# One block of records for the later modulation sums, and three weight loads moved ahead of rotary shuffles and an exchange of maxima

### Which function is being tuned?

```python
mod = jax.nn.silu(c) @ ada_w[layer] + ada_b[layer]
shift1, scale1, gate1, shift2, scale2, gate2 = jnp.split(mod[:, None, :], 6, axis=-1)
h = rmsnorm(x, norm1_w[layer]) * (1 + scale1) + shift1
gq, gk, gv, gr, g_lr, aq, ak, av, merge_a, merge_b = jnp.split(h @ w_in[layer], split_at, axis=-1)
...  # gated linear attention (4 heads) -> y_gla
y_attn = dilated_attention(aq, ak, av, positions) @ w_attn_branch[layer]   # rotary on q and k, 3 groups x 4 heads
mixed = jax.nn.sigmoid(merge_a) * y_gla + jax.nn.sigmoid(merge_b) * y_attn
x = x + gate1 * (mixed @ w_out[layer])
h2 = rmsnorm(x, norm2_w[layer]) * (1 + scale2) + shift2
hidden = causal_conv_ffn_hidden(h2, w_up[layer], conv_w[layer], conv_b[layer])
x = x + gate2 * (hidden @ w_down[layer])
return rmsnorm(x, final_norm_w)
```

### What was edited?

The sums over `ada_acc` are no longer issued in groups of six records between the steps of a product tile (`ada_part`), but as one block ahead of that tile (`ada_block`); the bank of the product tile is taken after the block. On SyncE the load of unit 6 (the first `qk` unit of the second pair) is issued ahead of shuffle 0; the loads of units 9 and 10 (`lr` and the first `gqk`) ahead of shuffle 3, the exchange and shuffle 4; the load of unit 11 (the first `gv`) ahead of shuffle 5. The order of the shuffles and the exchange among themselves stays as it was.

```diff
             for q in range(N_RAW):
                 what, n = RAW[q]
-                if what == "w" and n in (UNIT[("gqk", 0, 0)], UNIT[("gv", 1, 0)]):
-                    exchange(0 if n == UNIT[("gqk", 0, 0)] else 1)
-                if what == "w" and 6 <= n < 12:
+                if what == "w" and n in (7, 8):
                     shuffle(n - 6)
+                if what == "w" and n == UNIT[("gv", 1, 0)]:
+                    exchange(1)
                 if q > 3:
                     load(q)
+                if what == "w" and n == 6:
+                    shuffle(0)
+                if what == "w" and n == UNIT[("gqk", 0, 0)]:
+                    shuffle(3)
+                    exchange(0)
+                    shuffle(4)
+                if what == "w" and n == UNIT[("gv", 0, 0)]:
+                    shuffle(5)
...
-                ada = WITH_ADA.get((UNITS[n], t))
-                if ada is not None:
-                    take(i - 1)
-                    pe.wait_ge(raw_used, RAW_AT[("ada", KT * (ada + 1) - 1)] + 1)
+                if (UNITS[n], t) in WITH_ADA:
+                    ada_block(WITH_ADA[UNITS[n], t])
                 dst = take(i)
...
                         last = three(dst[:, :], w, tuple(v[:, k, :] for v in src), k == 0, k == nk - 1)
-                        if ada is not None and k < nk - 1:
-                            ada_part(ada, k)
                 last.then_inc(acc_ready, 1)
 
-            def ada_part(r, k):
-
-                dst = bank[TILE[("ada", r)] % 2]
-                for j in range(3 * k, min(3 * k + 3, 2 * KT)):
+            def ada_block(r):
+
+                dst = take(TILE[("ada", r)])
+                pe.wait_ge(raw_used, RAW_AT[("ada", KT * (r + 1) - 1)] + 1)
+                for j in range(2 * KT):
                     last = pe.matmul(dst[:, j:j + 1], ada_acc[:, j * P:(j + 1) * P], ones[:, 0:1],
                                      start=(j == 0), stop=True, skip_group_check=True)
-                    if j == 2 * KT - 1:
-                        last.then_inc(acc_ready, 1)
+                last.then_inc(acc_ready, 1)
```

### What did one profiled run look like?

One profiled execution on the slowest core, in us unless ns is written; L12 is line 12 of the kernel. 1 busy time (PEld: TensorE's weight loads), 2 busy tenths in 40 slices (PEclk: granted clock), 3 DMA queues, 4 the chain that ended last, 5 costly groups with the idle time before them and its releaser, 6 DMA issues.

```text
span 926.8 us, 11681 instructions
## 1 busy us (share of the span) xinstructions
PE 899.6 (97%) x4581; PEld 767.6 (83%) x4581; DVE 493.3 (53%) x568; ACT 369.0 (40%) x459; POOL 36.1 (4%) x33
## 2 busy tenths in 40 slices
PE   3999999999999999999999999999999999999996
PEld 3998788989898888887888888888888888888885
DVE  5877875637372737451444667555555555522223
ACT  6442216593533446252223334333333334322235
POOL 0010000000000000000022110000000000000003
PEclk9899999999999999999999999999999999999998
DMA  9965726214351434353233341333333332232202
GB/s 324 347 186 155 195 41 195 65 46 159 114 182 46 160 113 140 133 184 110 71 136 118 112 134 46 92 91 91 91 107 110 99 91 91 105 113 100 91 0 92
DMA packets 117101, 112.91 MB, mean 122 GB/s; under 512 B 7380, under 2 KB 107094, under 8 KB 114631
## 3 DMA queue, kind: packets, MB, share of 16 engines
q1 hardware_dynamic: 116343, 110.21, 38.0%
q10 hardware_dynamic: 720, 2.16, 0.7%
HBM read 104.80 MB, written 4.21 MB: 118 GB/s over the span
## 4 chain that ended last, share of the span: by engine, by line
PE 88%; SPq 3%; ACT 3%; DVE 3%; DMA 2%; issue 1%; DVEq 0%; ACTq 0%
PE bank L1700 25%; PE bank L1702 24%; PE bank L1701 24%; SPq L492 2%; PE bank L2020 1%; DMA raw<-in_w_in_dram 1%; PE bank L2174 1%; PE bank L1921 1%; PE bank L1820 1%; PE bank L1949 1%; DVE w_lo L1154 1%; PE bank L1916 1%; PE bank L2025 1%; PE bank L1815 1%; PE bank L1792 1%
## 5 line engine op out<-in xcount | busy, mean ns | idle before, releaser
L1700 PE MATMUL bank<-h_hi,w_hi 128*128 128x512 f32 x672 | 265.1, 395 | 1.6 <-DVE w_lo L1154 0.8
L1702 PE MATMUL bank<-h_hi,w_lo 128*128 128x512 f32 x672 | 261.7, 389 | 0.0
L1701 PE MATMUL bank<-h_lo,w_hi 128*128 128x512 f32 x672 | 261.6, 389 | 0.0
L1700 PEld LDWEIGHTS bank<-h_hi,w_hi 128*128 128x128 f32 x672 | 126.2, 188 | 28.2 <-issue 2.8
L1702 PEld LDWEIGHTS bank<-h_hi,w_lo 128*128 128x128 f32 x672 | 126.1, 188 | 26.4
L1701 PEld LDWEIGHTS bank<-h_lo,w_hi 128*128 128x128 f32 x672 | 126.3, 188 | 25.3 <-issue 0.2
L1154 DVE TENSOR_TENSOR w_lo<-raw,w_hi 128x2048 fp32r<-128x2048 f32 (+2 forms) x46 | 85.6, 1872 | 86.9 <-ACT w_hi L646 86.9
L1161 DVE TENSOR_TENSOR w_lo<-raw,w_hi 128x2048 fp32r<-128x2048 f32 x31 | 71.1, 2293 | 86.3 <-ACT w_hi L654 86.3
L1654 DVE SCALAR_TENSOR_TENSOR conv<-bank,vecs,conv 128x511 f32<-128x511 f32 x88 | 65.7, 748 | 65.8 <-ACT conv L1046 60.3
L646 ACT ACTIVATE w_hi<-raw 128x2048 fp32r<-128x2048 f32 (+2 forms) x44 | 71.7, 1642 | 50.2 <-DMA raw<-in_w_in_dram 50.1
L654 ACT ACTIVATE w_hi<-raw 128x2048 fp32r<-128x2048 f32 x31 | 59.1, 1906 | 69.3 <-PE bank L1702 69.3
(11 more groups left out here) (270 smaller groups left out, 1251.0 us busy)
## 6 DMA issues: line engine op xcount, KB each, us to landing
raw<-in_w_up_dram SPq DMA_DIRECT2D x44, 512.0 KB, 4.9
raw<-in_w_in_dram SPq DMA_DIRECT2D x19, 1024.0 KB, 5.2
raw<-in_ada_w_dram SPq DMA_DIRECT2D x16, 1024.0 KB, 5.4
raw<-in_w_down_dram SPq DMA_DIRECT2D x22, 512.0 KB, 3.6
raw<-in_w_in_dram SPq DMA_DIRECT2D x20, 512.0 KB, 5.2
ada_in<-in_ada_w_dram SPq DMA_DIRECT2D x16, 512.0 KB, 9.8
raw<-in_w_gla_branch_dram SPq DMA_DIRECT2D x4, 1024.0 KB, 5.1
raw<-in_w_out_dram SPq DMA_DIRECT2D x4, 1024.0 KB, 5.0
```

The source lines that it names most:

```text
L1700: pe.matmul(out_ap, wh, xh, start=first, stop=False, skip_group_check=True)
L1701: pe.matmul(out_ap, wh, xl, start=False, stop=False, skip_group_check=True)
L1702: return pe.matmul(out_ap, wl, xh, start=False, stop=last, skip_group_check=True)
```

### How long did it take before?

| | before |
|---|---|
| median of 3 runs | 927.73 us (926.24 to 928.46) |
| the profiled execution's own time | 928.56 us |
| its span in the trace | 926.8 us |
| TensorE (PE) busy | 899.6 us, 97% |
| TensorE weight loads (PEld) busy | 767.6 us, 83% |
| VectorE (DVE) busy | 493.3 us, 53% |
| ScalarE (ACT) busy | 369.0 us, 40% |
| TensorE's share of the chain that ended last | 88% |
| SyncE's queue (SPq), DMA in that chain | 3%, 2% |

### What did the forecast say?

TensorE was taken to bound the changed stages; 0.2 us from the blocks, 1.0 us from the covered eviction wait and 1.2 us from both weight stalls sum to 2.4 us, giving 925.4 us, range 923.8 to 927.4 us.

### Did it help?

The edit hardly moved the run time (+0.32%).

| | before | after |
|---|---|---|
| median | 926.94 us, 20 runs (925.67 to 928.52) | 930.11 us, 20 runs (926.30 to 933.53) |
| ratio | | 1.0032, 95% interval 1.0021 to 1.0042 |
| traced execution, own time and span | 928.56 us, 926.8 us | 926.30 us, 924.5 us |
| mean granted TensorE clock, mean of the runs | 0.9931 (35 runs of the experiments) | 0.9881 (20 runs) |

The kernel became 0.32% slower, and its runs now spread over 7 us where they spread over 3. The traced execution of the changed kernel is the shortest of its 20, and the traced one of the kernel before (928.56 us) is as long as its longest, so the two traces, read alone, say that the change gained 2.3 us. The trace after says what the change does in its best run; the loss has to be found in what differs from run to run.

The account below looks back on a forecast made before the run.

Parts of the forecast that it names:

- TensorE bounds the changed stages: Where the change acts, TensorE is busy 899.6 of 926.8 us; transfers, shuffles and vector work are hidden behind it.
- A block of 32 records takes about 3.5 us and saves 0.1 us on the scattered groups: At each modulation tile, a block takes about 3.5 us against 3.64 us in groups: 0.1 us saved per tile, 0.2 in all.
- The wait for an eviction ahead of the second tile is covered by the block, 1.0 us: At the second modulation tile, the block covers the 0.8 us wait for ScalarE and some 0.2 us of drain and restart.
- The load moved ahead of the first shuffle removes the stall of its unit: At unit 6, 1.4 us of lead exceed the weight stall; both weight stalls go, 1.2 us together with restarts.
- The load moved ahead of the exchange removes the other stall: Ahead of the exchange, the load gains far more lead; both weight stalls go, 1.2 us together with restarts.
- The strongest way to the other side: Shuffle transfers held up or scores delayed, and block weight loads at 0.19 us each: about 930.5 us; slower given 0.08.

### Why was the prediction wrong?

The main cause: putting 32 modulation records with one streamed column each into one block of 3.5 us made TensorE's granted clock fall from 2.4 to 1.2 GHz, behind the block or already within it, for 3.4 or 6.8 us at a time, while the kernel is bound by TensorE. The change made the kernel 0.32% slower, 930.11 us against 926.94 us (ratio 1.0032, interval 1.0021 to 1.0042). With the same blocks streaming 128 columns instead of one, in the same 3.49 us, the kernel took 926.34 us, no slower than before (ratio 0.9993, 0.9984 to 1.0002).

The prediction was 925.4 us, the sum of three gains on TensorE and no loss. Step by step:

- **TensorE bounds the changed stages.** Right: in the traces taken without the new blocks and with them it is busy for all of these stages but for waits of about a microsecond.
- **A block of 32 records takes about 3.5 us and saves 0.1 us on the scattered groups.** Right in the size at the full clock: 3.50 us in the changed kernel's trace, and where the clock stayed up a tile with its block took about 0.2 us less than with its groups (9.03 us against 9.23 us at the second tile). The step that failed is what it took for granted, that the clock stays where it was. Scattered, at most 0.6 us of these records had stood between two products, and in the trace before the clock stayed at 1.00 around both tiles. In a trace with the blocks alone (span 930.9 us) the clock fell 2.6 and 2.1 us after the blocks had begun; the second block then took 4.74 us, and the product records behind it started every 0.43 us instead of 0.23 us.
- **The wait for an eviction ahead of the second tile is covered by the block, 1.0 us.** Right: that wait of 0.8 us is absent from the trace after. From the last product ahead of the second tile to the first product of the next unit it took 9.27 us after and 10.40 us before, 1.1 us less with the block's own saving.
- **The load moved ahead of the first shuffle removes the stall of its unit.** Wrong. The load went out 2.4 us earlier (85.98 us instead of 88.40 us, of which 1.0 us is an earlier start of that execution), but the shuffle behind it landed later, and the rotary of another unit, which reuses the shuffle's buffer and stands ahead of the split on VectorE, waited 1.90 us for it. TensorE's stall there was 0.81 to 1.06 us in the four traces with the new order of the loads, and 0.34 and 0.88 us in the two with the old, so it varies by itself, and the new order did not remove it. The prediction asked only whether the scores would need the shuffle, and overlooked that the rotary writes into its buffer.
- **The load moved ahead of the exchange removes the other stall.** In the trace after, that stall of 0.45 us is gone. It was also absent from a trace with the old order, so little of it can be counted as a gain. With the loads moved alone the kernel took 927.72 us (ratio 1.0006, 0.9997 to 1.0014): together the moved loads are worth nothing that can be measured, where 1.2 us had been forecast.
- **The strongest way to the other side was slow weight loads in the block or a held-up transfer, 930.5 us.** The time came close to that by coincidence, for another reason. The weight loads kept their pace at the full clock: 32 records took 3.50 us.

The sizes fit together. Up to the same later product, a fall of 3.4 us behind the second block cost 1.6 us (10.64 us against 9.03 us without a fall) and one of 6.8 us cost 3.2 us (12.27 us), so two of the longer kind cost about 6.5 us (an estimate from these two), near the 7 us over which the runs of the changed kernel spread. The means over the runs agree: from blocks with 128 columns to blocks with one the mean granted clock fell from 0.9921 to 0.9881, which is 0.0040 x 928 us = 3.7 us of full-speed work, and the medians lie 3.8 us apart. This is an estimate, not a count of falls in each run, and the mean clock also takes in the end of the span, where the clock is low for 5.6 to 7.7 us after TensorE's last record and costs nothing. With the second tile alone a block the time was 927.26 us and the mean clock 0.9911.

The Trainium skill, TensorE: Matmul & The Clock Gate, section "Part 1: The HAM clock gate (the "warmup" mystery)", says that a monitor sets TensorE's clock ratio by how busy the engine has lately been, and that the ratio which it sets is only ever half or full. The traces agree on the two levels, 0.50 and 1.00. The busy time of the profile did not tell of the fall: it counts TensorE busy for all 3.50 us of the block, and yet the clock fell behind it.

What stays open is in which executions a block costs no fall, one of 3.4 us or one of 6.8 us. In the two falls that began within a block it was 6.8 us, in the two that began 0.8 to 0.9 us behind one 3.4 us, and one block passed without any; five blocks are too few for a rule. The falls of 6.8 us were seen in the kernel with the blocks alone; for the long runs of the changed kernel itself only the mean clock is known. The wide blocks also set the start flag at every matmul, and that was not tried without the columns.

### What carries over to other kernels?

Narrow matmul records that are harmless when they stand scattered in dense work may lower TensorE's clock when they are gathered, and the dense work behind them then pays. Before narrow records are gathered, look at the granted clock around other runs of narrow records in the trace, and compare the mean granted clock over several runs, since the shortest run can show a gain. Where such a block has to stay and its pace is set by weight loads, let each matmul stream more columns, into places that are not read: here 128 instead of one cost no time.

### What was not expected of the hardware?

A matmul record with a 128 x 128 weight load took the same time with 1 and with 128 streamed columns: 32 of them 3.50 and 3.49 us. And one kernel varied by 7 us between runs (926.30 to 933.53 us) on one core with nothing changed, at mean granted clocks of 0.983 to 0.993, the lowest in its three longest runs.
